# Routed experts in sections of 512 hidden columns, with each item's scatter placed in the next item's first section

### What does this kernel compute?

```python
def swiglu(t, w_gate, w_up, w_down):
    return (jax.nn.silu(t @ w_gate) * (t @ w_up)) @ w_down

def expert_block(args):
    xb, e = args
    return swiglu(xb, w_gate[e], w_up[e], w_down[e])
...
h = h + ffn(rmsnorm(h))        # layer 1: each token's two experts, weighted by their gates
# D_MODEL 1024, D_FF 2816, 8 experts, SEQ 256; everything in float32
```

### Which lines change?

The 22 gate and up pieces of an item become five sections of 512 hidden columns and one of 256. A section of 512 has two gate pieces (each half of the 1024 input rows) and then two up pieces; the pieces stay 1 MB. The silu, the product and the high and low copies of the turned product are made once for each section. The scatter's eight products go in pairs into two banks, after the second and after the fourth piece of the next item, and VectorE adds two chunks at once. The slots are transposed after piece 5, and the next item's gather comes after piece 26. At the loop's start a scatter of zeroed operands stands in for the missing previous item, and after the loop the last item's scatter is made by itself. On VectorE and ScalarE several small operations stand ahead of the split in the same step.

```diff
 PIECE = 2 * P
+SEC = 4 * P
+NSEC = -(-FF // SEC)
+WIDTHS = [min(SEC, FF - SEC * s) for s in range(NSEC)]
+GATE_UP = 2 * (FC // 2)
+GATE_END = [4 * s + 1 if WIDTHS[s] == SEC else 4 * s for s in range(NSEC)]
+UP_END = [4 * s + 3 if WIDTHS[s] == SEC else 4 * s + 1 for s in range(NSEC)]
+TURN_AT = [e for e in GATE_END[1:]] + [GATE_UP + 1]
+ONEHOT_AT, GATHER_AT, SLOTS_AT = GATE_UP - 1, GATE_UP + 4, GATE_END[1]
 
 
...
+                yield rows_piece(d, s * PIECE), SLOT
+
+        def item_pieces(g, u, d):
+            for s, width in enumerate(WIDTHS):
+                for w in (g, u):
+                    for r in range(0, D, SLOT * P // width):
+                        yield cols_piece(w[r:r + SLOT * P // width, :], SEC * s, width), SLOT
             for s in range(FF // PIECE):
                 yield rows_piece(d, s * PIECE), SLOT
...
             with act.Fori(0, n_items) as i:
                 for j in range(FFNN):
-                    s = j // 2
+                    if j == FFNN - 1:
+                        act.wait_ge(S.parts_used, i * FFNN + 2 * FFNN)
+                        for z in range(2):
+                            act.activation(y_hi[0:CAP, 512 * z:512 * z + 512], ps[0:CAP, 6 + z, :], ACT.Copy,
+                                           scale=gslot[0:CAP, :]).then_inc(S.y_hi_ready, 1)
                     if j + PARTS < FFNN:
                         item_high(i, j + PARTS)
-                    elif j < FFNN - 1:
+                    else:
                         item_high(i + 1, j + PARTS - FFNN)
-                    if j % 2 and s < FC // 2:
-
+                    if j in GATE_END:
+                        s = GATE_END.index(j)
                         act.wait_ge(S.parts_used, i * FFNN + (FFNN + j + 1))
                         if s >= 2:
-                            act.wait_ge(S.mhid_prod, i * (FC // 2) + (s - 1))
-                        act.activation(sgm[0:CAP, s % 2, :], ps[0:CAP, s % 2, 0:PIECE],
+                            act.wait_ge(S.mhid_prod, i * NSEC + (s - 1))
+                        act.activation(sgm[0:CAP, s % 2, 0:WIDTHS[s]], ps[0:CAP, s % 2, 0:WIDTHS[s]],
                                        ACT.Silu).then_inc(S.msilu_ready, 1)
-                    if j % 2 and 1 <= s <= FC // 2:
-                        act.wait_ge(S.ht_mm, i * (FC // 2) + s)
-                        act.activation(hm_hi[:, 2 * s - 2:2 * s, :],
-                                       ps[:, 4 + (s - 1) % 2, 0:2 * CAP].rearrange("p (c t) -> p c t", c=2),
+                    if j in TURN_AT:
+                        s = TURN_AT.index(j)
+                        n = WIDTHS[s] // P
+                        act.wait_ge(S.ht_mm, i * NSEC + (s + 1))
+                        act.activation(hm_hi[:, 4 * s:4 * s + n, :],
+                                       ps[:, 4 + s % 2, 0:n * CAP].rearrange("p (c t) -> p c t", c=n),
                                        ACT.Copy).then_inc(S.hm_hi_ready, 1)
-                act.wait_ge(S.parts_used, i * FFNN + 2 * FFNN)
...
+            dve.memset(ohT[0:CAP, :].bitcast(F32), 0.0).then_inc(S.y_lo_ready, 2)
             gathered_low(0)
             for j in range(1, PARTS):
                 item_low(0, j)
             dve.wait_ge(S.table_ready, 1)
-            slot_gates(0)
             n_items = dve.value_load(ntab[0:1, 0:1], min_val=NE, max_val=NE + MAXO)
+            def scattered(i, first):
+
+                for k in (first, first + 1):
+                    dve.wait_ge(S.scat_mm, 4 * i + (k + 1))
+                    dve.tensor_tensor(hT[:, 2 * k:2 * k + 2, META:T],
+                                      ps[:, 6 + k % 2, :].rearrange("p (c t) -> p c t", c=2),
+                                      hT[:, 2 * k:2 * k + 2, META:T], ALU.add).then_inc(S.h_item, 1)
+
             with dve.Fori(0, n_items) as i:
                 for j in range(FFNN):
-                    s = j // 2
+                    if j == 2:
+                        scattered(i, 0)
+                    if j == 4:
+                        scattered(i, 2)
+                    if j in UP_END:
+                        s = UP_END.index(j)
+                        w = WIDTHS[s]
...
+                        dve.wait_ge(S.msilu_ready, i * NSEC + (s + 1))
+                        dve.wait_ge(S.parts_used, i * FFNN + (FFNN + j + 1))
+                        if s >= 2:
+                            dve.wait_ge(S.ht_mm, i * NSEC + (s - 1))
+                        dve.tensor_tensor(hmTok[0:CAP, s % 2, 0:w], ps[0:CAP, 2 + s % 2, 0:w], sgm[0:CAP, s % 2, 0:w],
+                                          ALU.mult).then_inc(S.mhid_prod, 1)
+                    if j == FFNN - 1:
+                        for z in range(2):
+                            dve.wait_ge(S.y_hi_ready, 2 * i + (z + 1))
+                            dve.scalar_tensor_tensor(out=y_lo[0:CAP, 512 * z:512 * z + 512], in0=ps[0:CAP, 6 + z, :],
+                                                     scalar=gslot[0:CAP, :], in1=y_hi[0:CAP, 512 * z:512 * z + 512],
+                                                     op0=ALU.mult, op1=ALU.subtract).then_inc(S.y_lo_ready, 1)
                     if j + PARTS < FFNN:
                         item_low(i, j + PARTS)
-                    elif j + PARTS == FFNN:
-                        item_low(i + 1, 0)
-                    if j == FC + 2:
+                    else:
+                        item_low(i + 1, j + PARTS - FFNN)
+                    if j == ONEHOT_AT:
                         one_hot(i + 1)
-                    if j % 2 and s < FC // 2:
-                        dve.wait_ge(S.msilu_ready, i * (FC // 2) + (s + 1))
-                        dve.tensor_tensor(hmTok[0:CAP, s % 2, :], ps[0:CAP, 2 + s % 2, 0:PIECE], sgm[0:CAP, s % 2, :],
-                                          ALU.mult).then_inc(S.mhid_prod, 1)
-                    if j % 2 and 1 <= s <= FC // 2:
-                        dve.wait_ge(S.hm_hi_ready, i * (FC // 2) + s)
-                        dve.tensor_tensor(hm_lo[:, 2 * s - 2:2 * s, :],
-                                          ps[:, 4 + (s - 1) % 2, 0:2 * CAP].rearrange("p (c t) -> p c t", c=2),
-                                          hm_hi[:, 2 * s - 2:2 * s, :], ALU.subtract).then_inc(S.hm_lo_ready, 1)
-                for z in range(2):
-                    dve.wait_ge(S.y_hi_ready, 2 * i + (z + 1))
-                    dve.scalar_tensor_tensor(out=y_lo[0:CAP, 512 * z:512 * z + 512], in0=ps[0:CAP, 6 + z, :],
-                                             scalar=gslot[0:CAP, :], in1=y_hi[0:CAP, 512 * z:512 * z + 512],
-                                             op0=ALU.mult, op1=ALU.subtract).then_inc(S.y_lo_ready, 1)
-                item_low(i + 1, 1)
-                gathered_low(i + 1)
-                for c in range(DC):
-                    dve.wait_ge(S.scat_mm, DC * i + (c + 1))
-                    dve.tensor_tensor(hT[:, c, META:T], ps[:, c % 4, 0:SEQ], hT[:, c, META:T],
-                                      ALU.add).then_inc(S.h_item, 1)
-                slot_gates(i + 1)
-                item_low(i + 1, 2)
+                    if j in TURN_AT:
+                        s = TURN_AT.index(j)
+                        n = WIDTHS[s] // P
+                        dve.wait_ge(S.hm_hi_ready, i * NSEC + (s + 1))
+                        dve.tensor_tensor(hm_lo[:, 4 * s:4 * s + n, :],
+                                          ps[:, 4 + s % 2, 0:n * CAP].rearrange("p (c t) -> p c t", c=n),
+                                          hm_hi[:, 4 * s:4 * s + n, :], ALU.subtract).then_inc(S.hm_lo_ready, 1)
+                    if j == SLOTS_AT:
+                        slot_gates(i)
+                    if j == GATHER_AT:
+                        gathered_low(i + 1)
+            for k in (0, 2):
+                scattered(n_items, k)
             for i, (t0, n) in enumerate(OUT_TILES):
                 dve.wait_ge(S.out_mm, 2 * i + 2)
                 dve.tensor_copy(hnTok[0:n, i, 512:1024], ps[0:n, 2 * (i % 2) + 1, :]).then_inc(S.out_dve, 1)
...
+            def scatter(i, first):
+
+                if first:
+                    pe.wait_ge(S.h_item, 4 * i + 2)
+                else:
+                    pe.wait_ge(S.y_lo_ready, 2 * i + 2)
+                for k in (first, first + 1):
+                    for half in range(2):
+                        c = 2 * k + half
+                        for part, y in enumerate((y_hi, y_lo)):
+                            ins = mm(ps[:, 6 + k % 2, SEQ * half:SEQ * half + SEQ], y[0:CAP, P * c:P * c + P],
+                                     ohT[0:CAP, :], start=part == 0, stop=part == 1)
+                    ins.then_inc(S.scat_mm, 1)
+
...
             n_items = pe.value_load(ntab[0:1, 0:1], min_val=NE, max_val=NE + MAXO)
             with pe.Fori(0, n_items) as it:
-                pairs = FC // 2
                 for j in range(FFNN):
                     pe.wait_ge(S.lo_ready, it * FFNN + (FFNN + j + 1))
-                    s, z = j // 2, j % 2
```

(133 more changed lines are left out.)

### What does the profiler show before the change?

The page is one execution under the profiler, slowest core; times in us unless marked ns, Lnnn a source line. Parts: engine busy times, 40 slices in busy tenths (PEclk is TensorE's granted clock), DMA queues, the critical chain, the costliest instruction groups (busy, mean ns, idle before and its releaser), DMA issues.

```text
span 1590.0 us, 27529 instructions
## 1 busy us (share of the span) xinstructions
PE 1504.7 (95%) x11029; PEld 1356.9 (85%) x11029; DVE 1076.3 (68%) x1249; ACT 846.4 (53%) x913; POOL 49.5 (3%) x43
## 2 busy tenths in 40 slices
PE   6998888999998998898999999999999999999998
PEld 4987667999998987577997989979889799897996
DVE  4565633544435655523788888888888888888887
ACT  3443312343324452312676776767767767677675
POOL 1004000000000031000000000000000000000000
PEclk9999759999999998668999999999999999999999
DMA  8440003655525420007899989989899898998993
GB/s 251 146 133 1 2 1 113 209 182 167 178 86 157 146 80 1 1 1 222 255 370 286 357 315 348 384 289 349 323 348 375 296 348 335 325 364 308 348 391 110
DMA packets 273981, 353.87 MB, mean 223 GB/s; under 512 B 6936, under 2 KB 247920, under 8 KB 273792
## 3 DMA queue, kind: packets, MB, share of 16 engines
q1 hardware_dynamic: 272096, 352.65, 66.2%
q10 hardware_dynamic: 1568, 0.34, 0.1%
q0 software_dynamic: 256, 0.01, 0.0%
HBM read 351.92 MB, written 1.05 MB: 222 GB/s over the span
## 4 chain that ended last, share of the span: by engine, by line
PE 85%; DVE 8%; ACT 4%; issue 2%; DMA 1%; DVEq 0%; SPq 0%; ACTq 0%
PE ps L1717 68%; PE ps L1358 5%; PE ps L1439 2%; PE ps L1403 1%; PE ps L1882 1%; DVE w_lo L1153 1%; PE ps L1369 1%; PE ps L1665 1%; ACT arena L689 1%; DVE hnT L869 1%; PE ps L1895 1%; ACT wp_hi L564 1%; DVE stat L1106 1%; DVE arena L958 1%; DMA arena<-in_x 1%
## 5 line engine op out<-in xcount | busy, mean ns | idle before, releaser
L1153 DVE TENSOR_TENSOR w_lo<-ring_small,w_hi 128x2048 fp32r<-128x2048 f32 x191 | 437.4, 2291 | 125.4 <-ACT w_hi L713 120.7
L713 ACT ACTIVATE w_hi<-ring_small 128x2048 fp32r<-128x2048 f32 x191 | 365.9, 1917 | 188.8 <-PE ps L1717 188.8
L1717 PE MATMUL ps<-w_hi,xm_hi 128*96 128x256 f32 x1408 | 401.3, 285 | 1.4 <-DVE hT L1341 1.3
L1717 PE MATMUL ps<-w_hi,xm_lo 128*96 128x256 f32 x1408 | 395.6, 281 | 0.0
L1717 PE MATMUL ps<-w_lo,xm_hi 128*96 128x256 f32 x1408 | 394.1, 280 | 0.0
L1153 DVE TENSOR_TENSOR w_lo<-arena,w_hi 128x2048 fp32r<-128x2048 f32 x109 | 249.9, 2292 | 50.8 <-ACT w_hi L713 46.6
L713 ACT ACTIVATE w_hi<-arena 128x2048 fp32r<-128x2048 f32 x109 | 209.7, 1924 | 99.3 <-PE ps L1717 99.3
L1717 PEld LDWEIGHTS ps<-w_hi,xm_hi 128*96 128x96 f32 x1408 | 229.0, 163 | 3.0 <-issue 3.0
L1717 PEld LDWEIGHTS ps<-w_hi,xm_lo 128*96 128x96 f32 x1408 | 229.3, 163 | 0.0
L1717 PEld LDWEIGHTS ps<-w_lo,xm_hi 128*96 128x96 f32 x1408 | 228.6, 162 | 0.0
L1717 PE MATMUL ps<-w_hi,hm_hi 128*96 128x512 f32 x352 | 139.3, 396 | 0.0
(11 more groups left out here) (263 smaller groups left out, 2263.9 us busy)
## 6 DMA issues: line engine op xcount, KB each, us to landing
ring_small<-in_moe_w_gate SPq DMA_DIRECT2D x58, 1024.0 KB, 8.1
ring_small<-in_moe_w_up SPq DMA_DIRECT2D x57, 1024.0 KB, 8.7
ring_small<-in_moe_w_down SPq DMA_DIRECT2D x48, 1024.0 KB, 7.4
arena<-in_moe_w_down SPq DMA_DIRECT2D x40, 1024.0 KB, 8.4
arena<-in_moe_w_up SPq DMA_DIRECT2D x32, 1024.0 KB, 9.8
arena<-in_moe_w_gate SPq DMA_DIRECT2D x32, 1024.0 KB, 9.5
ring_small<-in_w_in SPq DMA_DIRECT2D x24, 1024.0 KB, 5.5
ring_small<-in_ffn_w_gate SPq DMA_DIRECT2D x11, 1024.0 KB, 5.3
```

The lines of the kernel that those rows point to most:

```text
L713: act.activation(w_hi[:, g % PARTS, :], slot(slot_no), ACT.Copy).then_inc(S.hi_ready, 1)
L1153: dve.tensor_tensor(w_lo[:, g % PARTS, :], slot(slot_no), w_hi[:, g % PARTS, :], ALU.subtract).then_inc(S.lo_ready, 1)
L1717: ins = mm(out, lhs[a], rhs[b], start=first and k == 0, stop=last and k == 2)
```

### What were the times without the change?

| what | value |
|---|---|
| time, median of 3 runs | 1593.51 us (1592.14 to 1593.93) |
| the profiled execution's own time | 1592.99 us |
| its span | 1590.0 us |
| TensorE busy over the span | 1504.7 us (95%) |
| VectorE busy | 1076.3 us (68%) |
| ScalarE busy | 846.4 us (53%) |
| 760 to 1590 us (the experts): TensorE, VectorE, ScalarE busy | 817.02, 706.69, 571.56 of 830.00 us |
| the same stretch: mean transfer rate | 326 GB/s |
| chain of waits, share on TensorE | 85% |

### What was expected?

TensorE was taken to set the pace in the experts. Savings of 21.6 us over eight items, less 4.9 us for the ninth scatter, zeroing and end waits, gave 16.7 us, so 1577 us, range 1568 to 1590 us.

### Did it help?

The kernel now needs 0.81% less time.

| what | before | after |
|---|---|---|
| time, median of 4 runs each | 1593.72 us | 1580.41 us |
| range of the runs | 1592.14 to 1595.16 | 1579.32 to 1581.86 |
| span of the profiled execution | 1590.0 us | 1578.4 us |
| TensorE busy | 1504.7 us | 1497.0 us |
| TensorE instructions | 11029 | 9119 |

The ratio is 0.9919, with a 95% interval from 0.9907 to 0.9931: 13.3 us faster. The two profiled spans differ by 11.6 us.

What follows compares the result with a forecast made beforehand.

Steps and rivals of the forecast that it cites:

- 2.7 us for an item: TensorE in the experts: products, stretch between items and turns together save 2.7 us an item, 21.6 us for eight.
- The wider products: Gate and up pieces: 512-column products take 2.77 us a piece against 2.83; twenty pieces save 1.2 us an item.
- fewer turns: Hidden product's turns in each item: six in place of eleven, by estimate saving 0.2 us.
- The stretch between items: Between two items: waits for VectorE's additions (0.68 and 0.21 us) and the slower second half go, saving 1.3 us.
- The start: Ahead of the loop: zeroing the operands of the first scatter costs about 2 us.
- The end: Behind the loop: a ninth scatter costs 1.9 us, its open wait for the last output's evictions about 1 us.
- The rival: VectorE's small work ahead of splits stalls TensorE 0.8 us in each of six sections: 38 us more, 1615 us; slower 0.07.

### Why the prediction held, and which steps of it missed

**The main cause.** The forecast was 1577 us, the kernel took 1580.4 us where the one before took 1593.7. The kernel is faster because an item takes 2.59 us less of TensorE, which sets the pace: 99.57 against 102.16 us, 8 x 2.59 = 20.7 us. Shown by doing either part alone: with the sections of 512 alone the period was 101.15 us (1.01 us less, 1586.5 us in all), with the scatter and the gather moved alone it was 100.60 us (1.56 us less, 1588.1 us). The forecast had 2.7 us for an item, and this step held. TensorE's busy time was 791.00 us of the 791.00 from 770 us to the end of the loop after, at a granted clock of 1.00, so what an item costs TensorE is what it costs the kernel. The wider pieces also cut the transfers' packets from 273981 to 190524, but neither kernel has a wait of TensorE in the experts that goes back to a transfer, and ScalarE's waits before the high parts go back to TensorE alone, so nothing of the gain is put down to them.

**The wider products.** Forecast: 1.2 us an item from the products and 0.2 us from fewer turns (a turn is the transposes of one section's hidden product). Measured: 1.01 us for both; one section of 512 with its turn takes 11.46 us where two pairs of 256 took 11.66 us, five times an item. The gain is small because a product's cost is nearly all in its columns: 2.77 us for 12 products of 512 is 231 ns each, 2.83 us for 24 of 256 is 118 ns each, so one wide product in place of two saves 5 ns; by the section it is 4 ns (0.20 us for 48 pairs). The Trainium skill, in "TensorE: Matmul & The Clock Gate", section "Wait — 56ns, not 53.3ns?", gives a fixed cost of about 2.5 ns for a matmul at full clock; an estimate from it for the 240 pairs replaced would be 0.6 us an item. This trace has about 1 us an item, nearly twice that, and the measurement decides. The fewer turns gave nothing: the section takes 0.34 us beyond its 48 products (four transposes and a later first product), and two turns before took 0.17 us each.

**The stretch between items.** Forecast: 1.3 us an item, from TensorE's waits for the residual additions and a slower second half of the scatter. Measured: 1.56 us. The table of waits agrees: 5.4 and 1.3 us of TensorE's waits over the experts before, none of them inside the loop after. The rows give the parts: 0.89 us of waits at a boundary, the two halves of the scatter 1.03 and 1.34 us before and 0.95 us each after, and some 0.2 us in the slots and the first gate product.

**The start.** Forecast: 2 us for zeroing the operands of the first scatter. That was wrong: the zeroing (0.91, 0.91 and 0.27 us on VectorE, 759.45 to 761.70 us) lies under the first gather, which TensorE runs from 757.08 for 6.75 us. TensorE's one wait for a split in the first item, 0.7 us, only takes back what it gained by no longer turning the slots ahead of the loop: from the first gather to the second piece it is 767.28 - 757.08 = 10.2 us after and 766.05 - 755.87 = 10.2 us before. So the start costs nothing.

**The end: the term that was mis-sized.** Forecast: 1.9 us for a ninth scatter and 1 us for its open waits, 2.9 us. Measured: 9.7 us from the last down product to the output's transposes. In the kernel before that stretch was 8.2 us, but it held the gather and the scatter that belong to an item's period (7.5 of it), so only 0.6 us was extra there. The end therefore costs 9.7 - 0.6 = 9.1 us, 6 us above the forecast. It missed that the last scatter is a serial chain with nothing beside it: the evictions, in which ScalarE and VectorE read the output out of TensorE's banks (2.9 us of waiting), half a scatter, the additions (2.6 us of waiting), the other half at half clock, the last addition. And a useless split stands in it: with that split moved out of the chain, the stretch fell to 8.0 us.

The profiled spans close so: 20.7 for the periods and 1.5 for one item before whose first products ran at half clock, less 9.1 for the end, 1.2 for a first gather that started later (757.08 against 755.87) and 0.3 for the output behind its transposes' start (7.6 against 7.3), is 11.6, as measured. The later start arose ahead of the changed code and is no effect that could be shown. That the time came out only 3 us above the forecast is in part luck: an end dearer by 6 us and a saving in the periods smaller by 0.9 us were partly made up by the 2 us priced for a zeroing that cost nothing.

**The rival.** The forecast named as the way to slower that VectorE's small work in bursts ahead of a split would make TensorE wait for the split, 1615 us. Nothing of the kind happened: in the loop TensorE waits once, 0.7 us, and even behind two additions of 1.28 us in all VectorE's next split still waited for ScalarE:

```profile
973.62 1.28 DVE L1336 TENSOR_TENSOR hT<-ps,hT 128x512 f32<-128x512 f32 x2
975.15 2.29 DVE L1170 TENSOR_TENSOR w_lo<-arena,w_hi 128x2048 fp32r<-128x2048 f32 x1 [0.25 <-ACT w_hi L729]
```

The danger was the reverse. With the splits put ahead of the small work the kernel took 1674.0 us, 93.6 us more. TensorE then waited 58.4 us in the loop and was withheld some 32 us of clock, since a split waits for a buffer that TensorE frees, and the additions and the product that TensorE wants one or two pieces later wait behind it. Both parts of the change need the order: 41.5 us of these waits were for the additions of the moved scatter and 16.9 us for the product of a wide section. So the order is not a gain in itself (the two parts alone already sum to the whole) but the condition under which work can be moved into the sections. The forecast did not price it.

### What carries over to other kernels?

Work moved from between two iterations into the next one pays where the slot it fills is one in which its operands have long been ready; on engines that work in order, its evictions then have to stand ahead of the big operation that itself waits for the pacing engine. Count what the move exposes at the end of the loop as a chain of waits, link by link, and not as the busy time of the work; with eight iterations it ate over two fifths of the gain. Wider products alone save only the fixed cost of each, here 4 to 5 ns in 236.

### What did the runs show of the hardware?

The granted clock fell to one half (1.2 GHz of 2.4) around TensorE's short waits, mostly after them. In the kernel with the splits first TensorE has 24 waits of 2.1 to 2.8 us in the loop; by its windows the clock fell at 18 of them, as a rule 0.1 to 1.6 us after TensorE had resumed and twice in the last half microsecond of the wait, and at six not at all. At one of them TensorE waited 2.1 us, ran on at full clock for 1.4 us and then at half clock (0.50) until about 1067.6 us, with products of 256 columns 213 ns apart and not 118; the windows of that kernel from 1061 to 1069 us have 1.00, 0.82, 0.50 and 0.83 for it. At the end of the kernel after, the rows for 1564 to 1574 us show a fall at about 1565.4 us, behind the wait of 2.9 us and the half scatter, as the wait of 2.6 us began:

```profile
1564.00:1567.00 3.00, 1.21 (x8) 1.00 (x8) 2.70 (x3) 0.36 (x1) 0.00 (x0) 0.74 0.00 0
1567.00:1570.00 3.00, 2.06 (x8) 1.78 (x8) 1.58 (x3) 0.00 (x0) 0.00 (x0) 0.50 0.03 5
1570.00:1574.00 4.00, 3.22 (x16) 3.20 (x16) 1.38 (x2) 0.94 (x2) 0.00 (x0) 0.50 0.00 0
```

The second half of that scatter has its products 0.21 us apart where the first half has 0.12, and the sixteen transposes take 3.68 us where they took 1.97 us before at full clock. The Trainium skill, "TensorE: Matmul & The Clock Gate", section "What's actually happening", says that the half clock is the default and that activity releases it. The rows of the kernel with the splits first agree with the second part: there the clock was back at full from 1067.7 us on, after TensorE had worked without a wait since 1062.88 us.

Falls also came where the waits are below a microsecond. Between two items, where TensorE waits 0.68 and about 0.2 us and otherwise has small products (which of the two matters, no run separates), the clock fell in one of seven boundaries before and in two of seven with the sections alone; each cost about 1.5 us. This is the windows row of the latter at one of them:

```profile
865.00:868.00 3.00, 3.00 (x8) 1.95 (x9) 2.66 (x4) 0.13 (x1) 0.00 (x0) 0.50 1.05 386
```

In the profiled executions of the three kernels that have the scatter moved and no wait in the loop beyond the first item, every item from the second on had the same period, so the move may also spare such falls; one profile of each is too few to say how often.
